# A decoder trunk on eight cores: the division of the attention's shares moves from DVE to POOL

**Profiler page.** How to read it: one execution, slowest core, us unless ns; L and a number is a source line. 1 busy time by engine, 2 the same in 40 slices (tenths; PEclk the granted TensorE clock), 3 DMA queues, 4 the chain that set the end, 5 groups by cost and what they waited for, 6 DMA issues and landing times.

```text
span 2433.5 us, 37885 instructions; the slowest of 8 cores (2412.6 to 2433.5 us)
## 1 busy us (share of the span) xinstructions
PE 1985.7 (82%) x12578; PEld 1063.4 (44%) x12578; DVE 1091.2 (45%) x2516; ACT 906.5 (37%) x2014; POOL 631.4 (26%) x918
## 2 busy tenths in 40 slices
PE   3698884557886999999968898665689689999998
PEld 2465552323333544545435565432234344545453
DVE  2577763438634121221236877643694323030306
ACT  2565652334436211112126766423354450303033
POOL 3233331010004323323223333301000250506052
PEclk9799986768998999999988999877799799999999
DMA  9300037647546121211070000585665620404013
GB/s 204 63 2 1 1 71 133 160 145 238 185 141 105 21 53 18 53 18 18 1 103 18 1 1 1 105 152 161 203 213 199 124 42 1 70 1 70 1 18 139
DMA packets 120775, 198.13 MB, mean 81 GB/s; under 512 B 11110, under 2 KB 73510, under 8 KB 120588
## 3 DMA queue, kind: packets, MB, share of 16 engines
q0 software_dynamic: 49120, 63.74, 16.9%
q1 hardware_dynamic: 69164, 127.79, 16.6%
q10 hardware_dynamic: 2304, 4.20, 0.5%
HBM read 237.54 MB, written 22.04 MB: 107 GB/s over the span
## 4 chain that ended last, share of the span: by engine, by line
PE 59%; DVE 15%; DMA 8%; issue 7%; ACT 6%; POOL 3%; another core or an unknown queue 1%; DVEq 0%; ACTq 0%; SPq 0%; POOLq 0%
PE PS L2025 19%; PE PS L2010 17%; PE PS L690 5%; PE PS L1633 3%; PE PS L1659 3%; DVE KV L1908 3%; DVE cacc L865 3%; DVE hn L468 2%; DMA Win<-w_in 2%; DMA mk_o<-kvo 2%; PE PS L478 2%; PE PS L543 1%; PE PS L531 1%; PE PS L1733 1%; ACT hn L455 1%
## 5 line engine op out<-in xcount | busy, mean ns | idle before, releaser
L2025 PE MATMUL PS<-Wdn,aT 128*128 128x512 bf16 (+1 forms) x2176 | 471.7, 379 | 14.8 <-POOL aT L2135 14.8
L2084 DVE TENSOR_TENSOR xP<-PS,xP 128x512 f32<-128x512 f32 x256 | 176.9, 691 | 680.7 <-PE PS L2025 680.7
L2010 PE MATMUL PS<-hfT,Wup 128*128 128x416 bf16 (+1 forms) x2560 | 457.9, 340 | 1.8 <-ACT hfT L485 1.8
L2051 ACT ACTIVATE rl<-PS 128x416 f32<-128x416 f32 (+1 forms) x320 | 164.5, 514 | 633.5 <-PE PS L2010 630.0
L2010 PEld LDWEIGHTS PS<-hfT,Wup 128*128 128x128 bf16 x2560 | 249.9, 98 | 198.9 <-issue 9.6
L2025 PEld LDWEIGHTS PS<-Wdn,aT 128*128 128x128 bf16 (+1 forms) x2176 | 210.7, 97 | 275.0 <-issue 21.1
L2135 POOL TENSOR_TENSOR aT<-rl 128x416 bf16<-128x416 f32 (+1 forms) x320 | 281.1, 879 | 154.4 <-ACT rl L2051 154.0
L478 PE MATMUL PS<-identb,hn 128*128 128x128 bf16 (+1 forms) x848 | 90.6, 236 | 155.0 <-DVE hn L468 70.7
L478 PEld LDWEIGHTS PS<-identb,hn 128*128 128x128 bf16 (+1 forms) x848 | 59.8, 104 | 197.5 <-issue 192.6
L690 PE MATMUL PS<-Wout,hT 128*128 128x512 bf16 x512 | 142.0, 430 | 0.0
L1633 PE MATMUL PS<-Aw,hxT 128*128 128x512 bf16 x512 | 128.1, 404 | 1.5 <-DVE Pm L1926 1.5
(11 more groups left out here) (318 smaller groups left out, 2704.0 us busy)
## 6 DMA issues: line engine op xcount, KB each, us to landing
KV<-ck SPq DMA_DIRECT2D x32, 1024.0 KB, 7.8
KV<-cv SPq DMA_DIRECT2D x32, 1024.0 KB, 5.4
qb<-hqd SPq DMA_DIRECT2D x32, 512.0 KB, 5.4
Wup<-w_up POOLq DMA_DIRECT2D x16, 1024.0 KB, 10.1
Wdn<-w_down POOLq DMA_DIRECT2D x16, 1024.0 KB, 18.2
xP<-xp SPq DMA_DIRECT2D x8, 1024.0 KB, 18.8
Win<-w_in POOLq DMA_DIRECT2D x8, 1024.0 KB, 29.4
y_p<-yo SPq DMA_DIRECT2D x16, 512.0 KB, 2.6
```

Of the source, the lines that this page charges most:

```text
L2010: ins = e.matmul(ps[:, 0:t1 - t0], lhsT=Wup[:, c % 3, kk, fc * 128:(fc + 1) * 128], rhs=hfT[:, kk, t0:t1], start=kk == 0, stop=kk == 7)
L2025: ins = e.matmul(ps[0:rows, :], lhsT=aT[:, fc, j * 128:j * 128 + rows], rhs=Wdn[:, (2 * fq + fc // 4) % 3, fc % 4, hf * 512:(hf + 1) * 512 ...
L2051: e.activation(out=rl[:, q % 2, 0:t1 - t0], in_=PS[:, i % 6, 0:t1 - t0], func=AF.Relu).then_inc(s_ff[i % 6], 1)
L2084: e.tensor_tensor(out=xv, in0=PS[0:ffn_rows(j), i % 6, :], in1=xv, op=ALU.add).then_inc(s_ff[i % 6], 1)
```

**Starting point.**

| what | before |
|---|---|
| median of 3 runs (lowest to highest) | 2434.67 us (2433.61 to 2475.03) |
| the profiled execution: its time, its span | 2435.42 us, 2433.5 us |
| spans of the 8 cores | 2412.6 to 2433.5 us |
| PE busy | 1985.7 us (82%) |
| DVE busy | 1091.2 us (45%) |
| ACT busy | 906.5 us (37%) |
| POOL busy | 631.4 us (26%) |
| chain that ended last | PE 59%, DVE 15%, DMA 8%, issue 7%, ACT 6%, POOL 3% |

**Task.**

```python
hq = (_rmsnorm(x, g_xa) @ w_cq).reshape(B, S, XA_HEADS, XA_HEAD_DIM)
sc = jnp.einsum('bshd,bmhd->bhsm', hq, mem_k.astype(hq.dtype)).astype(f32) * (XA_HEAD_DIM ** -0.5)
p = jax.nn.softmax(sc, axis=-1).astype(x.dtype)
att = jnp.einsum('bhsm,bmhd->bshd', p, mem_v.astype(x.dtype)).reshape(B, S, D_MODEL)
x = x + att @ w_co
```

**Modification.** DVE keeps the reciprocals of the row sums. The multiplication of the exponentials with them, with its waits and its signal, moves to POOL, which runs through the tiles in order: the roots of the first four norms, then for each tile the four multiplications and the root of the norm four tiles on. ACT gets a wait: since DVE no longer orders it, exp into a half of `Pun` waits until POOL has read what the pair two before left there. The complete diff:

```diff
--- before.py
+++ after.py
@@ -1767,6 +1767,8 @@
             def exp(t, hp):
                 u = 2 * (16 * l + t) + hp
                 e.wait_ge(s_nm, u + 1)
+                if u >= 2:
+                    e.wait_ge(s_pn, u - 1)
                 for hh in range(2):
                     e.activation(out=Pun[:, hp, hh, :], in_=PS[:, SB[u % 3], hh * MEM:(hh + 1) * MEM], func=AF.Exp,
                                  bias=sms[:, u % 4, 0, hh:hh + 1], accum_out=sms[:, u % 4, 1, hh:hh + 1]).then_inc(s_ex, 1)
@@ -1851,13 +1853,6 @@
                 u = 2 * (16 * l + t) + hp
                 e.wait_ge(s_ex, 2 * u + 2)
                 e.reciprocal(out=sms[:, u % 4, 2, :], in_=sms[:, u % 4, 1, :]).then_inc(s_rc, 1)
-                e.wait_ge(s_rc, u + 1)
-                if hp == 0 and t >= 2:
-                    e.wait_ge(s_pTf, 16 * l + t - 1)
-                for hh in range(2):
-                    ins = e.tensor_scalar(out=Pn[:, t % 2, 2 * hp + hh, :], in0=Pun[:, hp, hh, :],
-                                          scalar1=sms[:, u % 4, 2, hh:hh + 1], scalar2=None, op0=ALU.mult)
-                ins.then_inc(s_pn, 1)
 
             def add(t, hf):
                 e.wait_ge(s_of, 2 * (16 * l + t) + hf + 1)
@@ -1937,9 +1932,24 @@
                 yield
 
         def pool_att(e, l):
+            def normalise(t, hp):
+                u = 2 * (16 * l + t) + hp
+                e.wait_ge(s_rc, u + 1)
+                if hp == 0 and t >= 2:
+                    e.wait_ge(s_pTf, 16 * l + t - 1)
+                for hh in range(2):
+                    ins = e.tensor_scalar(out=Pn[:, t % 2, 2 * hp + hh, :], in0=Pun[:, hp, hh, :],
+                                          scalar1=sms[:, u % 4, 2, hh:hh + 1], scalar2=None, op0=ALU.mult)
+                ins.then_inc(s_pn, 1)
+
             APOOL.inc(e.memset(att_s[:], 0.0), l, "attz")
-            for n in range(16):
-                pool_rstd(e, l * N_PER + N_ATT + n, 128)
+            for t in range(4):
+                pool_rstd(e, l * N_PER + N_ATT + t, 128)
+            for t in range(16):
+                for hp in range(2):
+                    normalise(t, hp)
+                if t + 4 < 16:
+                    pool_rstd(e, l * N_PER + N_ATT + t + 4, 128)
 
         def kv_load(e, l, t):
             q = 2 * R * l + t
```

**Outcome.** Run time stayed within half a per cent, down by 0.45%.

| | before | after |
|---|---|---|
| median of 7 runs | 2433.61 us | 2423.86 us |
| ratio, 95% interval | | 0.9955 [0.9941, 0.9969] |
| spans of the 8 cores, profiled execution | 2412.6 to 2433.5 us | 2398.5 to 2423.9 us |
| DVE busy, POOL busy (slowest core) | 1091.2 us, 631.4 us | 1062.7 us, 761.7 us |

The kernel became 0.45% faster, about 11 us. Some executions of every kernel, up to 2721 us, fall into a slower state of the chip; the ratios leave them out, and without them the medians are 2433.2 and 2422.0 us (the medians given with the experiments are of all executions, up to 2.2 us above those of the others). The profile after is that of core 6, the one before of core 0.

A forecast was written before the change was run, and what follows sets the result against it. DVE was taken to hold the attention stage's first half, PE the second. About 3 us saved in each of two layers, 6 us in all, gave a forecast of 2429 us, between 2416 and 2442.

The forecast's parts named there:

- That DVE holds the stage only while it multiplies keys, and PE behind that: Attention stage: DVE busy 38.37 of 40 us from 580 us; PE holds the second half, 37.48 of 40 from 660 us.
- 1.4 us per tile leaves DVE, but only part of it becomes time: Attention stage, 580 to 620 us: 5.8 us of four tiles leaves DVE, about 3.7 us of the 40 is open.
- Next to nothing to be won up to 580 us, because the loads of keys set the pace there: Attention stage, 540 to 580 us: key loads also set the pace, so little gain was counted.
- the DMA share of 0.84: Attention stage, 540 to 580 us: DMA 0.84 busy, given with the claim that key loads also set the pace.
- The part behind 580 us: First half of the attention stage, 580 to 620 us window: about 3 us gained in each of two layers.
- POOL fits: POOL's multiplications, 922 ns each, 3.7 us per tile, end near 621 us, some 1.2 us before PE's transposition at 622.26.
- The slow case that the forecast feared: POOL beside busy DVE needs 1672 ns, 6.7 us per tile, 1.3 us late at each transposition; no gain, about 2455 us.
- The last tile: End of the attention stage's tiles: only this one may show a little of POOL's longer path; no size given.

**Why the prediction was right, and which of its terms was too small.**

The measured outcome, 0.45% or about 11 us less (2423.86 us after 2433.61), lies in the forecast range of 2416 to 2442 us and has the forecast sign. The forecast of 2429 us counted on 6 us, a little over half of it. The figures below are means of 8 cores and 2 layers where nothing else is said.

**The main cause.** The gain is DVE's time in the first part of the attention stage, while DVE multiplies the cached keys of the decode rows between the prompt's tiles. That stretch shrank from 99.1 to 94.4 us per layer, and the whole stage by 5.2 us, in two layers 10.3 us. Where POOL divided and DVE made the same multiplications once more, into a tile that nobody reads, the stretch went to 102.2 us and the kernel to 2447.78 us: POOL's own order by itself does not bring the gain.

**That DVE holds the stage only while it multiplies keys, and PE behind that: right.** With POOL dividing the first nine of sixteen tiles and DVE the others, the kernel kept the whole gain (ratio 0.9957 against 0.9955). Behind the products of keys PE holds the stage: from 660 to 700 us it was busy for 37.48 of 40 us before and 37.49 after, though DVE had lost 5.8 us of work there.

**1.4 us per tile leaves DVE, but only part of it becomes time: right.** The stretch holds the divisions of eight tiles. With their waits they took 12.0 us of DVE per layer, 1.5 us per tile, and the stretch gave 4.7. The rest came back in three ways: DVE's products beside POOL took 3.5 us more, its waits for PE's scores rose from 6.2 to 8.1 us and its waits for loads from 2.2 to 3.3 us.

**Next to nothing to be won up to 580 us, because the loads of keys set the pace there: too little.** This is the term that was mis-sized. By the tenth of a layer's 16 loads of keys, at about 580 us, the kernel after is already 1.9 us ahead per layer. 1.0 us of this is won before the stretch from 540 to 580 us, for which alone a reason was given: between the first two loads, where DVE used to divide the first tile while products were ready to go, it gains 1.3 us, and gives back 0.3 up to the fourth. The other 0.9 us is won from the fourth load to the tenth, where 4.3 us of divisions and their waits left DVE. Loads do take part there: the waits for them rose from 2.2 to 3.1 us, those for scores from 1.6 to 2.8, and the products took 1.1 us more. But the DMA share of 0.84, from which the forecast read its limit, does not say who waits. The waits do: in the kernel before, from 540 to 580 us, DVE waited for PE's scores for 5.4 us of the 40 and for a load for 2.8, by the profile one of the queries (`qb`) that the keys are multiplied with (us, times, longest):

```profile
DVE sms L1847 <- PE PS L1633: 5.4, 3, 3.2
DVE KV L1908 <- DMA qb<-hqd: 2.8, 2, 1.4
```

With POOL dividing the first four tiles only, the tenth load was 2.2 us ahead and the stretch kept 1.6 us. The part behind 580 us gave 2.8 us where about 3 were forecast. Two layers of 1.9 us are most of what the sum lacked.

**POOL fits: right.** A multiplication has a median of 927 ns, where 922 had been read from a like one in the mixer, and a tile's shares were ready 1.55 us before PE took them, where 1.2 us had been counted (over all cores and layers the median in the stretch is 1.47 us, the least 0.37). The slow case that the forecast feared, 1672 ns each, did not come; the longest took 1442 ns. The last tile, where a little of the longer path was to show, was ready only 0.25 us ahead, and the tail took 86.1 us after 85.9.

**Left out: that the two engines slow one another.** The forecast had no term for it, and that it cost so little was luck. DVE's products rose from 418 to 443 ns on the mean of the profiled cores. With the division left out on both engines (POOL multiplied one column of each pair's 512 only) they took 420 ns, and the stretch 93.2 us in place of 94.4, so the price that reaches the end is about 1.2 us of the stretch per layer (2.1 of the whole stage: 211.9 in place of 214.0 us). That run also removed POOL's longer time, so the two are not told apart within these figures.

**What to carry to other kernels.**

Work taken off the engine that holds a stretch pays only until the next holder is reached: here 12 us per layer left DVE and about 5 of them became time, and the waits of the relieved engine (here for PE's scores, and less for loads) say who is next. A busy DMA does not by itself hold a stretch; read how long the compute engine that eats the loads waits for them (here 2.2 us of 99), not the busy share. If one engine's work is moved only where it is on the path (nine tiles of sixteen), nothing of the gain is lost.

**What the runs showed of the hardware.**

POOL's multiplication reads SBUF, the memory of the tiles, while DVE multiplies two tensors of SBUF, and both get slower. DVE's products rose from 418 to 443 ns on the mean of the profiled cores, with a maximum of 682 (426 before). Of POOL's 1024 multiplications on all cores the 534 beside no product took 924 ns on the mean and at most 933; of the 490 beside one, 260 took over 1100 ns, up to 1446. DVE's search for the maxima, which reads PSUM, was not touched, 688 ns on the mean before and 689 after:

```profile
L1847 DVE TENSOR_REDUCE sms<-PS 128x2 f32<-128x512 f32 x64 | 43.9, 688 | 87.3 <-PE PS L1633 87.3
```

```profile
L1849 DVE TENSOR_REDUCE sms<-PS 128x2 f32<-128x512 f32 x64 | 44.0, 689 | 95.2 <-PE PS L1633 95.0
```

The Trainium skill's page "GPSIMD Engine Reference", section "8. Key points", says that GpSimd shares its SBUF interfaces with VectorE and that instructions of VectorE with two SBUF inputs contend for them; these traces agree.

The delays are short, though, and not every product has one. 642 products began and ended within one multiplication of POOL: 360 of them took their usual time (at most 430 ns), 275 took over 500 and none more than 682, 264 above the usual 418, while each of POOL's multiplications lasts at least 916. The Trainium skill's page "SBUF — State Buffer", section "SBUF: two separate sides", describes the shared pair as held for a whole instruction, while the other side blocks. A product that waited for a whole multiplication of POOL would have taken over 1.3 us, and none did. DVE seems to be held for part of POOL's instruction only; which part, these runs do not show.

How much slower POOL is depends on the columns. Where it multiplied one column in place of 256, a multiplication had a median of 300 ns (min/median/max, ns), so by an estimate from this and the 927 ns each further column took about 2.5 ns; DVE's 256 columns took 350 ns in all.

```profile
L1941 POOL TENSOR_SCALAR Pn<-Pun,sms x64: 284/300/825, 520.0 to 1879.2; 128x1 bf16<-128x1 f32 x64
```
